# A mixer and mixture-of-experts block: slots, last loads, the spread of the final gain and the order of two stages are changed

**Trace summary.** How to read it: one execution, slowest core, us unless ns; L and a number is a source line. 1 busy time by engine, 2 the same in 40 slices (tenths; PEclk the granted TensorE clock), 3 DMA queues, 4 the chain that set the end, 5 groups by cost and what they waited for, 6 DMA issues and landing times.

```text
span 1103.1 us, 13356 instructions
## 1 busy us (share of the span) xinstructions
PE 1032.2 (94%) x5358; PEld 525.3 (48%) x5358; DVE 274.4 (25%) x533; ACT 265.3 (24%) x508; POOL 47.3 (4%) x96
## 2 busy tenths in 40 slices
PE   8999999999999999999999999898989999989897
PEld 6979997443434343434343434343434333343333
DVE  6477775211111111111111111111111011111113
ACT  5756655411111111111111121011111111111112
POOL 2052210100000000000000000000000000000000
PEclk9999999999999999999999999999999999999999
DMA  9842479999999999999999999999999999999993
GB/s 332 310 167 105 154 260 410 416 421 433 430 433 430 434 430 433 433 430 434 429 434 431 430 435 430 434 429 433 433 430 433 431 435 429 431 434 430 432 424 143
DMA packets 28393, 431.90 MB, mean 392 GB/s; under 512 B 2700, under 2 KB 3783, under 8 KB 14023
## 3 DMA queue, kind: packets, MB, share of 16 engines
q1 hardware_dynamic: 28000, 430.88, 92.3%
q0 software_dynamic: 288, 0.55, 0.3%
q10 hardware_dynamic: 70, 0.02, 0.0%
HBM read 430.39 MB, written 1.05 MB: 391 GB/s over the span
## 4 chain that ended last, share of the span: by engine, by line
PE 68%; DMA 24%; DVE 4%; ACT 2%; issue 1%; another core or an unknown queue 1%; SPq 0%; DVEq 0%; ACTq 0%
PE psum L1429 65%; DMA ring<-in_w_gu 22%; PE psum L1820 2%; DMA ring<-in_w_in 1%; DVE small L1344 1%; DVE small L1334 1%; DVE small L1345 1%; DVE small L1339 1%; ACT small L881 1%; PE psum L1585 0%; DVE small L1341 0%; ACT hn L841 0%; PE psum L1806 0%; ACT w L709 0%
## 5 line engine op out<-in xcount | busy, mean ns | idle before, releaser
L1429 PE MATMUL psum<-ring,x 128*64 128x512 f32 x2048 | 459.4, 602 | 19.1 <-DMA ring<-in_w_gu 18.5
L1429 PEld LDWEIGHTS psum<-ring,x 128*64 128x64 f32 x2048 | 161.2, 139 | 299.7 <-issue 293.3
L1429 PE MATMUL psum<-ring,small 128*64 128x512 f32 (+1 forms) x1056 | 228.3, 585 | 27.7 <-DVE small L1345 26.8
L1334 DVE TENSOR_TENSOR small<-psum,small 128x512 f32<-128x512 f32 x31 | 21.5, 692 | 548.0 <-PE psum L1820 548.0
L1429 PEld LDWEIGHTS psum<-ring,small 128*64 128x64 f32 (+1 forms) x1056 | 78.5, 136 | 165.3 <-issue 160.8
L881 ACT ACTIVATE small<-psum 128x512 f32<-128x512 f32 x62 | 33.6, 594 | 373.3 <-PE psum L1429 373.3
L892 ACT ACTIVATE x<-psum 64x512 f32<-64x512 f32 x62 | 36.6, 591 | 263.2 <-PE psum L1429 262.5
L1429 PE MATMUL psum<-h_hi,w 128*128 128x256 f32 x384 | 78.7, 294 | 1.9 <-DVE w L984 1.1
L1429 PE MATMUL psum<-x,small 128*128 128x512 f32 x136 | 65.3, 605 | 0.0
L1429 PEld LDWEIGHTS psum<-h_hi,w 128*128 128x128 f32 x384 | 61.9, 191 | 3.2 <-issue 1.7
L1429 PE MATMUL psum<-small,hn 128*128 128x128 f32 x512 | 59.9, 275 | 0.4 <-ACT hn L841 0.4
(11 more groups left out here) (249 smaller groups left out, 650.4 us busy)
## 6 DMA issues: line engine op xcount, KB each, us to landing
ring<-in_w_gu SPq DMA_DIRECT2D x55, 4096.0 KB, 45.5
ring<-in_w_down SPq DMA_DIRECT2D x27, 4096.0 KB, 42.7
ring<-in_w_gu SPq DMA_DIRECT2D x17, 2048.0 KB, 13.2
ring<-in_w_down SPq DMA_DIRECT2D x9, 2048.0 KB, 13.0
ring<-in_w_in SPq DMA_DIRECT2D x7, 2048.0 KB, 17.5
ring<-in_w_o SPq DMA_DIRECT2D x2, 2048.0 KB, 7.8
ring<-in_w_fox_out SPq DMA_DIRECT2D x1, 2048.0 KB, 7.8
ring<-in_w_mla_out SPq DMA_DIRECT2D x1, 2048.0 KB, 8.7
```

The lines of the kernel that those rows point to most:

```text
L1334: nc.vector.tensor_tensor(gt, turned_view[0], bias(it, u, 0), ALU.add).then_inc(gate_read, 1)
L1429: return nc.tensor.matmul(o, lhsT, rhs, start=start, stop=stop, skip_group_check=True)
```

**Timings so far.**

| what | before |
|---|---|
| device time, median of 3 runs | 1104.15 us (1104.01 to 1104.91) |
| the profiled execution: its own time, its span | 1104.83 us, 1103.1 us |
| busy in the span: TensorE, VectorE, ScalarE | 1032.2, 274.4, 265.3 us |
| DMA rate 50 to 100, 100 to 150 us | 151, 134 GB/s |
| DMA rate 150 to 200, 400 to 1000 us | 397, 432 GB/s |
| TensorE idle behind loads of w_gu, in all | 18.5 us, 9 times |
| granted clock 1040 to 1060 us | 0.91 |
| chain that ended last: TensorE, DMA | 68%, 24% |

**Reference program.**

```python
def token_mixer(h, ...):
    proj = h @ w_in      # q, k, v, forget logits, two latents, gate logits
    ...                  # forgetting attention -> y_fox; latent attention with rope -> y_mla
    gates = jax.nn.sigmoid(gate_logit.reshape(B, S, 2, D_MODEL) + b_merge)
    merged = gates[:, :, 0] * (y_fox @ w_fox_out) + gates[:, :, 1] * (y_mla @ w_mla_out)
    return merged @ w_o

def expert_ffn(xb, w_gu, b_gu, w_d, b_d):
    gu = xb @ w_gu + b_gu
    gate = jnp.minimum(gu[..., :EXPERT_FF], SWIGLU_LIMIT)
    up = jnp.clip(gu[..., EXPERT_FF:], -SWIGLU_LIMIT, SWIGLU_LIMIT)
    return ((up + 1.0) * gate * jax.nn.sigmoid(SWIGLU_ALPHA * gate)) @ w_d + b_d

def reference(x, ...):
    x = x + token_mixer(rms_norm(x, g_attn_norm), ...)
    x = x + moe_ffn(rms_norm(x, g_ffn_norm), ...)   # top 4 of 32 experts, softmax over the chosen logits
    return rms_norm(x, g_final)
```

**Patch.**

- The order of the slots is new, with slot 11 first. Query tokens, rope, trig and latent tiles move from slot 10 and hn to slot 11, and qm to hn; slot 11 is then free after the last qmT copy. The split of the merged activations moves from slot 5 to the gate slot 9, as do the turned sums of the router; slot 5 is then free after the last gate tile, slot 9 after the last logits. The slot of w_o's second half is refilled by halves.
- First stage: w_in's first q chunk comes in two loads, TensorE begins the first two column tiles with its front half, and the trig steps of VectorE and a square root of ScalarE come later.
- Routing: hn is stored plain and read with a stride of 4 by the gather; the second tile's logits come before the turning of the biases.
- The last 24 loads are of 2 MB instead of pairs; the last one comes in pieces of two, one and one quarters.
- g_final is spread and copied in the last step but one, between its chunks.

The diff, cut to its core; the moved block of trig steps and the new homes of small tiles are left out where they only move:

```diff
@@ -53,10 +53,10 @@
-ORDER = [3, 10, 11, 4, 0, 8, 9, 1, 7, 5, 6, 2]
+ORDER = [11, 3, 5, 10, 4, 0, 8, 1, 7, 2, 6, 9]
 SLOT_AT = 2 * ORDER
 LIES_AT = [ORDER.index(_s) for _s in range(SLOTS)]
-H_SLOT, W_SLOT, Y_SLOT, GATE_SLOT, ATT_SLOT = 5, 6, 8, 9, 10
+H_SLOT, W_SLOT, Y_SLOT, GATE_SLOT, ATT_SLOT, TURN_SLOT = 5, 6, 8, 9, 10, 11
 FEW = 64
@@ -97,6 +97,7 @@
 LAST_HALF = 2 * len(SPLIT) - 1
+LAST_ROWS = (0, 2, 3, 4)
 CONSTS = 51
@@ -127,6 +128,8 @@
         ws = [special[W_SLOT + b] for b in range(2)]
+        merged_parts = [special[GATE_SLOT][:, 2048 * (1 - i):2048 * (2 - i)].rearrange("p (k s) -> p k s", k=KT)
+                        for i in range(2)]
         last_rest = special[(C_O + 1) % PRE_RING]
@@ -182,18 +183,21 @@
     vf = home(ATT_SLOT, 0, [TT, FOX])
-    qm = home(ATT_SLOT, 1024, [HEADS, SEQ])
-    km = home(ATT_SLOT, 3072, [HEADS, SEQ])
-    vm = home(ATT_SLOT, 5120, [TT, FOX])
-    ropetmp = home(ATT_SLOT, 6144, [4, TT, HEADS * HALF])
-    qlT = home(ATT_SLOT, 7168, [2, SEQ])
-    ckT = home(ATT_SLOT, 7680, [SEQ])
-    trig = home(ATT_SLOT, 7936, [4, TT * 2 * HALF])
-    qtok = hn[:, :, 0:768]
-
-    spj = home(ATT_SLOT, 1024, [TT, N_SMALL])
-    kcat = home(ATT_SLOT, 1024 + TT * N_SMALL, [TT, QK])
-    vec = home(ATT_SLOT, 1024 + TT * N_SMALL + TT * QK, [P])
+    km = home(ATT_SLOT, 1024, [HEADS, SEQ])
+    vm = home(ATT_SLOT, 3072, [TT, FOX])
+    qm = hn[:, :, :].rearrange("p t d -> p (t d)").rearrange("p (h s) -> p h s", h=HEADS)
+    qtok = home(TURN_SLOT, 0, [TT, HEADS * QK])
+    ropetmp = home(TURN_SLOT, 1536, [4, TT, HEADS * HALF])
+    qlT = home(TURN_SLOT, 2560, [2, SEQ])
+    ckT = home(TURN_SLOT, 3072, [SEQ])
+    trig = home(TURN_SLOT, 3328, [4, TT * 2 * HALF])
+    cT = home(TURN_SLOT, 3584, [SEQ])[0:HD + BR, :]
+    fgt = home(TURN_SLOT, 3840, [6, TT * HEADS])
+    spj = home(TURN_SLOT, 0, [TT, N_SMALL])
+    kcat = home(TURN_SLOT, TT * N_SMALL, [TT, QK])
+    vec = home(TURN_SLOT, TT * N_SMALL + TT * QK, [P])
@@ -210,12 +214,11 @@
     wr = part(2048, [KT, NE], small)
-    last_raw = slot((C_O + 1) % PRE_RING)
-    sumT = last_raw[:, SLOT // 2:SLOT].rearrange("p (k s) -> p k s", k=KT)
+    sumT = [home(GATE_SLOT, 2048 * t, [KT, SEQ])[:, :, 0:P] for t in range(TT)]
     parts = part(1248, [TT, P], small)
     bg_raw = part(0, [FF], small)[0:2 * NE, :]
-    junk = [sumT[:, 0:KT // 2, :].rearrange("p k s -> p (k s)"), hn[:, 1, :]]
+    junk = [sumT[0], hn[:, 1, :].rearrange("p (k s) -> p k s", k=KT)]
@@ -229,7 +232,7 @@
     staged = slot(0)[:, 0:TT * D].rearrange("p (t d) -> p t d", t=TT)
-    gfin = slot(0)[:, TT * D:TT * D + D]
+    gfin = slot(SLOT_AT[0])[:, 0:D]
     gfin_rows = small[0:KT, 2560:2688]
@@ -452,12 +459,9 @@
-    def in_fours(v):
-
-        return v.rearrange("p (c q k) -> p c k q", c=2, k=4)
-
-    def in_tiles(v):
-        return v.rearrange("p (c k q) -> p c k q", c=2, k=4)
+    def in_tile(f):
+        return slice(4 * P * (f // 4) + f % 4, 4 * P * (f // 4 + 1), 4)
@@ -503,7 +507,12 @@
                 chunk_read(c - PRE_RING)
-            load(c, pre[c])
+            if c == C_Q:
+                (dst, src), = pre[c]
+                sp.dma_start(dst[:, 0:KT // 2, :], src[:, 0:KT // 2, :]).then_inc(q_front_here, 16)
+                load(c, [(dst[:, KT // 2:KT, :], src[:, KT // 2:KT, :])])
+            else:
+                load(c, pre[c])
             if c == C_QKV:
@@ -518,6 +527,11 @@
             sp.dma_start(expert_slot(p), weights(ee, k)).then_inc(slot_in[SLOT_AT[p]], 16)
+        def load_half(n, h):
+            part = slice(SLOT // 2 * h, SLOT // 2 * (h + 1))
+            sp.dma_start(expert_slot(n)[:, part], weights(n // PER_E, n % PER_E)[:, part])\
+              .then_inc(slot_in[SLOT_AT[n]], 16)
@@ -536,17 +550,26 @@
             if s == (C_O + 1) % PRE_RING:
-                bank_full(sp, "lt1")
+                sp.wait_ge(w_split, LAST_HALF + 1)
+                load_half(n, 1)
+                bank_full(sp, "o3")
+                load_half(n, 0)
+                continue
+            if s == TURN_SLOT:
+                bank_full(sp, "qmT3")
+                sp.wait_ge(bias_ready, 2 * HEADS)
             elif s < PRE_RING:
                 sp.wait_ge(w_used, 3)
-            elif s in (H_SLOT, W_SLOT):
+            elif s == H_SLOT:
+                bank_full(sp, f"gate{2 * HEADS - 1}")
+            elif s == W_SLOT:
                 bank_full(sp, "o3")
             elif s == GATE_SLOT:
-                sp.wait_ge(merged_split, 4)
+                bank_full(sp, "lt1")
             else:
@@ -558,21 +581,19 @@
                 load_pair(n, it)
-        for n in range(2 * AHEAD + turns * BODY, NE * PER_E - 4, 2):
-            sp.wait_ge(chunk_done, last_in_slot(n + 1) + 1)
-            load_pair(n)
-        sp.wait_ge(chunk_done, last_in_slot(NE * PER_E - 4) + 1)
-        load_expert(NE * PER_E - 4)
+        for n in range(2 * AHEAD + turns * BODY, NE * PER_E - 3):
+            sp.wait_ge(chunk_done, last_in_slot(n) + 1)
+            load_expert(n)
         for n in range(NE * PER_E - 3, NE * PER_E):
             else:
-                src, here = ((w_gu_v[:, NE - 1, 1, 1, :], last_gu_here) if n == NE * PER_E - 3 else
-                             (w_dn_v[:, NE - 1, 1, :], last_down_here))
-                for k in range(2):
-                    half = slice(SLOT // 2 * k, SLOT // 2 * (k + 1))
-                    sp.dma_start(expert_slot(n % BODY)[:, half], src[:, half]).then_inc(here[k], 16)
+                src, here, ends = ((weights(NE - 1, 3), last_gu_here, (0, 2, 4)) if n == NE * PER_E - 3 else
+                                   (weights(NE - 1, 5), last_down_here, LAST_ROWS))
+                for k, (lo, hi) in enumerate(zip(ends, ends[1:])):
+                    part = slice(SLOT // 4 * lo, SLOT // 4 * hi)
+                    sp.dma_start(expert_slot(n % BODY)[:, part], src[:, part]).then_inc(here[k], 16)
@@ -722,8 +746,6 @@
             act.wait_ge(lat_sq, 2 * t + 2)
-        act.wait_ge(lat_ms, 1)
-        nc.scalar.activation(tiny[:, 16:20], tiny[:, 12:16], ACT.Sqrt).then_inc(lat_rt, 1)
         def evac_heads(name, dst, b):
@@ -732,6 +754,9 @@
             evac_heads(f"qk{i}", qf[:, 2 * i:2 * i + 2, :], bank[6 + i % 2])
+            if i == 1:
+                act.wait_ge(lat_ms, 1)
+                nc.scalar.activation(tiny[:, 16:20], tiny[:, 12:16], ACT.Sqrt).then_inc(lat_rt, 1)
             if i % 2:
@@ -813,7 +838,8 @@
             was_read(act, f"o{2 * t + 1}")
-            nc.scalar.activation(junk[t], x[:, t, :], ACT.Square, accum_out=tiny[:, t:t + 1]).then_inc(sq_x, 1)
+            nc.scalar.activation(junk[t], x[:, t, :].rearrange("p (k s) -> p k s", k=KT), ACT.Square,
+                                 accum_out=tiny[:, t:t + 1]).then_inc(sq_x, 1)
             root_of_mean(t, 2 + t)
@@ -823,9 +849,8 @@
             t, c = i // 2, i % 2
-            evac(f"hT{i}", sumT[:, 4 * c:4 * c + 4, t * P:t * P + P], bank[i].rearrange("p (k s) -> p k s", k=4))
-
-        act.wait_ge(w_split, LAST_HALF + 1)
+            evac(f"hT{i}", sumT[t][:, 4 * c:4 * c + 4, :], bank[i].rearrange("p (k s) -> p k s", k=4))
         sum_square(0)
@@ -838,8 +863,7 @@
             act.wait_ge(rstd_ready, 1 + t)
-            nc.scalar.activation(in_tiles(hn[:, t, :]), in_fours(x[:, t, :]), ACT.Copy, scale=tiny[:, 6 + t:7 + t])\
-              .then_inc(xn_ready, 1)
+            nc.scalar.activation(hn[:, t, :], x[:, t, :], ACT.Copy, scale=tiny[:, 6 + t:7 + t]).then_inc(xn_ready, 1)
         for t in range(TT):
@@ -997,6 +1021,8 @@
                 ins.then_inc(w_split, 1)
+            elif j == 0:
+                ins.then_inc(q_front_split, 1)
@@ -1328,7 +1354,10 @@
                         continue
-
+                    if final and i == m - 2:
+                        for c, b in ((0, out_bank), (1, turn_bank)):
+                            dve.wait_ge(gfin_turned, c + 1)
+                            nc.vector.tensor_copy(gfin[:, 512 * c:512 * c + 512], b).then_inc(gfin_ready, 1)
@@ -1456,9 +1482,8 @@
                     filled(f"xT{i}", ins)
-            if t == 0:
-                pe.wait_ge(vec_here, 16 * 5)
-                filled("vecT", nc.tensor.transpose(bank[7][:, 0:35], vec[0:35, :], ident[0:35, 0:35]))
+        pe.wait_ge(vec_here, 16 * 5)
+        filled("vecT", nc.tensor.transpose(bank[7][:, 0:35], vec[0:35, :], ident[0:35, 0:35]))
         pe.wait_ge(consts, 3)
@@ -1648,7 +1683,7 @@
             for k in range(2):
-                ins = mm_split(bank[4 + i][:, :], split(hs, every, 2 * part + k, slice(t * P, t * P + P)),
+                ins = mm_split(bank[4 + i][:, :], split(merged_parts, every, 2 * part + k, slice(t * P, t * P + P)),
                                split(half_split(half), every, k, slice(c, c + 512)),
@@ -1670,7 +1705,7 @@
                 lanes = slice(NE * (k % 4), NE * (k % 4) + NE)
-                ins = mm(bank[t][lanes, 0:P], wr[:, k, :], sumT[:, k, t * P:t * P + P], k < 4, k >= 4)
```

(98 more changed lines are left out.)

**Forecast.** The prediction took the weight stream to bound the experts' stage, with TensorE's work after its last wait setting the end; 4.5 (stream) + 4.3 (tail loads) + 1.1 (spread of g) = 9.9 us gave 1094.3 us, range 1089.5 to 1099.0.

**Outcome.** Slower: a run takes 3.1% more time than it did.

The changed kernel takes 1138.31 us (median of 4 runs, 1137.61 to 1139.13) against 1104.08 us before: a ratio of 1.0311, 95% interval 1.0293 to 1.0329. The forecast was 1094.3 us.

A forecast was written before the change was run, and what follows sets the result against it.

The forecast's parts named there:

- The step that failed: Experts' gather: its strided weight loads cost under 1 us per two experts, hidden behind the weight stream.
- The slower end that the prediction did name: Experts to end: emptier queue after 190 us starves stream, TensorE's clock low, strided gather adds time; 1107 us, slower chance 0.03.
- First stage: forecast 1 us sooner: First stage: TensorE starts the q columns at 22.28 us and could at 21.2, a gain of 1 us.
- The routing: forecast 2 us sooner: Routing: plain hn copies fall from 4.22 to about 2.1 us, second tile's logits go earlier; ScalarE chain about 2 us shorter.
- The stream: forecast 4.5 us sooner: Expert weight stream: less backlog and an earlier first chunk let it end some 4.5 us sooner.
- the thirteenth load: Expert stream: with only twelve slots it waits for the experts' first chunk at 204.08 us, so freed slots don't save two loads.
- Slot 11 was to load near 85 us: Stream before the experts: freed slot 11 loads in a hole of the stream near 85 us.
- The 2 us of backlog: Stream's end: it now ends near 1083 us against 1081 from 180 loads, so only some 2 us can go.
- The tail: forecast 4.3 + 1.1 us: Kernel's end: 2 MB loads remove wait and slow clock, about 4.3 us; moving the spread of g wins 1.1 us.
- The early spread of g_final: Tail: the spread delays closing matmuls to 1093.15 us with y ready at 1091.98; moved to where TensorE waits, 1.1 us.
- the last load in three pieces: Tail: splitting the last load keeps the stream from eating the about 4.3 us won by 2 MB loads.

**Why the prediction was wrong.**

**The main cause.** The change stores hn, the normed tokens that the gather loads as weights, plain, and lets the gather read them with a stride of 4 float32. Each weight load then takes 329 ns instead of 192, the 32 gather matmuls of two experts 7.63 us instead of 3.84, and TensorE's period for two experts grows from 54.03 to 57.75 us. TensorE never waits for an expert load any more, so it, and no longer the weight stream, sets the end. The kernel before with this part alone took 1135.13 us against 1104.56; the whole change with hn back in tile order (neighbouring columns) took 1102.57 us instead of 1138.31. So the part costs 30.6 us alone and 35.7 us in the change. The other parts together gain 2.0 us where the stream sets the end (1102.57 against 1104.56) and lose 3.2 where TensorE does (1138.31 against 1135.13): with them the first gather starts 3.6 us later (198.43 against 194.82 us), and there a later start counts in full.

**The step that failed.** The prediction said that the strided weight loads cost under 1 us per two experts and are hidden behind the stream. They cost 3.8 us, 16 times; by the pages the gather takes 62.0 us more (121.9 against 59.9). The idea of hiding was sound: the stream needs 25.2 MB / 432 GB/s = 58.2 us for two experts, and TensorE, at 54, stood 4.2 us below it. But that room is not a gift to each period. The loads of all twelve slots had been issued before the first gate matmul, and this lead had to be used up first: TensorE first waited for a load at 694 us. Its waits came to only 18.5 us in 9 pieces. Two of them in the trace before (the wait in brackets):

```profile
695.61 7.09 PE L1429 MATMUL psum<-ring,x 128*64 128x512 f32 x32 [1.49 <-DMA ring<-in_w_gu]
...
812.19 8.78 PE L1429 MATMUL psum<-ring,x 128*64 128x512 f32 x32 [2.63 <-DMA ring<-in_w_gu]
```

Behind the last five waits 32 matmuls took 8.78 us instead of 7.09. Without waits the gate and up matmuls took 448.5 us in all, 10.9 less than before. So 18.5 + 10.9 = 29.4 us were there to hide in, and 62.0 is more by 32.6; 30.6 were measured. With half of the gather strided, TensorE had 31.0 us more to do and the kernel took 1.2 us longer; with all of it, 29.4 us more came on top. The slower end that the prediction did name, 1107 us, has a starved stream, a low clock and the gather's time in it, and the three together cost only 3 us there; the gather's time alone cost ten times that, and the stream was not starved.

The trace of before had a warning. Two kinds of transposes have weight loads of the same shape, one with a stride of 4 and one with neighbouring columns (the second in another view, with min/median/max and the first and last start):

```profile
L1820 PEld LDWEIGHTS psum<-ident,small 128*128 128x128 f32 x256 | 34.6, 208 | 33.6 <-ACT small L881 27.2
```

```profile
L1662 PEld LDWEIGHTS psum<-ident,x x16: 138/140/143, 184.0 to 189.6; 128*128 128x128 f32 x16
```

That is 68 ns more for a stride of 4. The prediction names no row for its price. The 208 ns stand only 16 ns above the 192 of the gather's own loads, which are another kind and of neighbouring columns, and 32 times 16 ns would be 0.5 us. Even 68 ns a load, 2.2 us per two experts, would have been twice the figure it used and 35 us in all, more than the 29.4; the measured difference in a gather's load is 137 ns.

**First stage: forecast 1 us sooner, came 1.8 us later.** The q columns do start 1.9 us sooner, thanks to the split q load. But the trig steps of VectorE now stand between the exponential and the logarithm of the forget gates; ScalarE waits 1.94 us there, empties its banks late, TensorE idles 2.81 us, and the granted clock of the next stretch is 0.84 (between the levels of 1.2 and 2.4 GHz, as part of the stretch is at the lower). With hn back in tile order, the kernel took 1098.64 us with the steps early and 1102.57 with them late, and with them early the transposes behind the q and k columns start 1.8 us sooner than before (56.45 against 58.27 us; 60.05 in the change). The prediction looked at what the early start gives and not at what the moved block delays.

**The routing: forecast 2 us sooner, came 1.0 us later.** The two copies of hn were forecast to fall from 4.22 to 2.1 us and took 2.17. But the gather had waited for them only 0.4 us before and its first weight load 0.6, so with plain hn alone it started 0.5 us sooner by the copies. In the whole change the granted clock is 0.69 and then 0.50 in the 4 us ahead of the gather (1.00 before), TensorE is busy with the steps ahead of it until it starts, 3.1 us after the copies are done, and the shorter copies do not count.

**The stream: forecast 4.5 us sooner.** In the fastest kernel (the change with hn in tile order and the trig steps early) the thirteenth load is issued 1.9 us sooner than before, and the kernel's last loads end about 1 us sooner, by an estimate (2.2 against 2.6 MB were moved from 1076 to 1090 us, 0.4 MB at 432 GB/s). That the thirteenth load caps what the two freed slots bring is borne out: the stream is emptier there from 150 to 200 us (356 against 397 GB/s). Slot 11 was to load near 85 us; in the change the first expert load was issued at 115.06 us, behind those of w_o. The 2 us of backlog that was to go besides did not show. Its working was loose as well: 180 loads of 4.85 us are 873 us, not 876, so the stream's end by its own figures is 1077 and not 1081 us, and 2 + 1 + 2 us are 5, not 4.5.

**The tail: forecast 4.3 + 1.1 us.** In the fastest kernel the closing matmuls start 6.3 us sooner than before; less 1 us from the stream, some 5.3 us are the tail's, near the forecast. The early spread of g_final gives 1.0 us of it: the gap before the closing matmuls falls from 1.9 to 0.9 us. One wait for a load, 0.97 us, comes back near the end, though the stream was not to eat into the gain. How the rest splits between single loads and the last load in three pieces was not tried. In the whole change the gap is 0.9 us too, but the loads give nothing, since TensorE no longer waits for one.

**The sum.** Of the forecast 9.9 us, 5.9 are seen in the fastest kernel (1098.64 against 1104.56 us), which differs from the change in two parts.

**What to carry to other kernels.**

Lay an operand that TensorE loads as weights over and over so that neighbouring columns are neighbours in memory, and pay for the turn once, in the copy that writes it: here 2 us once against 3.8 us sixteen times. Before calling a cost hidden behind a stream, add it up over all turns and set it against the waits that the trace shows and the slow stretches behind them (here 29.4 us), not against the difference of the two periods (here 4.2 us, 16 times); buffers that ran ahead have already spent part of that difference. Before shortening a step, read how long the next one waited for it: here 0.6 us, for copies of 4.22. When a block of small steps is moved, look for the engine that waits for what stands behind it.

**What the runs showed of the hardware.**

- Weight loads of 128x128 float32 took 192 ns at a step of 4 bytes, 196 at 8 and 329 at 16, and the gather of 32 such matmuls 3.84, 3.93 and 7.63 us, which is 120, 123 and 238 ns for each. For transposes 4 and 16 bytes gave 140 and 208 ns.
- ScalarE's copy of 128x1024 float32 into hn took 2.16 us where it read with a step of 16 bytes, and 1.14 us plain.
- In the changed kernel an idle stretch of TensorE of 2.81 us was followed by a granted clock of 0.84 over 8 us. The block of steps that caused it took 3.3 us on VectorE; with hn in tile order, moving it back was worth 3.9 us.
- In the kernel before, waits of 2.3 to 2.6 us for a load were followed by 32 matmuls in 8.78 us and waits of 1.1 to 1.5 us by 32 in 7.09; but one wait of 2.67 us was followed by 7.09 too. What decides is not shown.
